# Low-rank input products split into tiles of 32 columns and 128 tokens on four groups of output partitions

**Trace summary.** How to read it: one execution, slowest core, us unless ns; L and a number is a source line. 1 busy time by engine, 2 the same in 40 slices (tenths; PEclk the granted TensorE clock), 3 DMA queues, 4 the chain that set the end, 5 groups by cost and what they waited for, 6 DMA issues and landing times.

```text
span 2426.8 us, 49004 instructions
## 1 busy us (share of the span) xinstructions
PE 2387.5 (98%) x20321; PEld 2259.6 (93%) x20321; DVE 1531.6 (63%) x1885; ACT 1211.5 (50%) x1593; POOL 17.0 (1%) x33
## 2 busy tenths in 40 slices
PE   9999999989999999999999999999999999999998
PEld 9999899989998899999999999999999888999886
DVE  7587578656774455657789885655855444455445
ACT  5587464264554456754654345365444333444343
POOL 0000000000000000000000000000000000000000
PEclk9999999999999999999999999999999999999999
DMA  9455566305556654575466565565666666666664
GB/s 273 122 175 176 166 183 183 115 26 171 179 166 191 189 160 154 156 228 157 148 183 180 165 186 162 182 190 153 191 199 175 190 184 190 183 185 186 186 187 147
DMA packets 216553, 419.83 MB, mean 173 GB/s; under 512 B 17056, under 2 KB 19440, under 8 KB 215648
## 3 DMA queue, kind: packets, MB, share of 16 engines
q1 hardware_dynamic: 207520, 397.98, 54.5%
q0 software_dynamic: 2560, 10.59, 1.5%
q10 hardware_dynamic: 6288, 8.56, 1.3%
HBM read 410.80 MB, written 6.29 MB: 172 GB/s over the span
## 4 chain that ended last, share of the span: by engine, by line
PE 93%; DVE 4%; ACT 1%; issue 1%; DMA 0%; DVEq 0%; SPq 0%; ACTq 0%
PE ps L494 28%; PE ps L495 28%; PE ps L496 28%; PE ps L711 3%; DVE wlo L360 1%; PE ps L719 1%; PE ps L626 1%; PE ps L640 1%; ACT whi L356 1%; PE ps L942 0%; DMA regions<-in_xT 0%; PE ps L728 0%; DVE act_lo L2178 0%; PE ps L957 0%; PE ps L1016 0%
## 5 line engine op out<-in xcount | busy, mean ns | idle before, releaser
L360 DVE TENSOR_TENSOR wlo<-wraw,whi 128x1024 fp32r<-128x1024 f32 x752 | 917.5, 1224 | 812.5 <-ACT whi L356 811.2
L356 ACT ACTIVATE whi<-wraw 128x1024 fp32r<-128x1024 f32 x752 | 793.7, 1059 | 1065.8 <-PE ps L496 1045.9
L494 PE MATMUL ps<-act_hi,whi 128*128 128x256 f32 (+2 forms) x4480 | 1277.5, 285 | 11.8 <-DVE act_lo L2178 6.9
L495 PE MATMUL ps<-act_lo,whi 128*128 128x256 f32 (+2 forms) x4480 | 1263.0, 282 | 0.0
L496 PE MATMUL ps<-act_hi,wlo 128*128 128x256 f32 (+2 forms) x4480 | 1262.0, 282 | 0.0
L494 PEld LDWEIGHTS ps<-act_hi,whi 128*128 128x128 f32 x4480 | 844.8, 189 | 17.8 <-issue 9.6
L495 PEld LDWEIGHTS ps<-act_lo,whi 128*128 128x128 f32 x4480 | 847.2, 189 | 1.1
L496 PEld LDWEIGHTS ps<-act_hi,wlo 128*128 128x128 f32 x4480 | 845.0, 189 | 0.0
L495 PE MATMUL ps<-wlo,regions_r 128*128 128x512 f32 x512 | 203.1, 397 | 0.0
L496 PE MATMUL ps<-whi,regions_r 128*128 128x512 f32 x512 | 203.1, 397 | 0.0
L494 PE MATMUL ps<-whi,regions_r 128*128 128x512 f32 x512 | 203.1, 397 | 0.0
(11 more groups left out here) (357 smaller groups left out, 1496.6 us busy)
## 6 DMA issues: line engine op xcount, KB each, us to landing
wraw<-in_a_w_in SPq DMA_DIRECT2D x128, 512.0 KB, 3.7
wraw<-in_w_up SPq DMA_DIRECT2D x128, 512.0 KB, 3.8
wraw<-in_w_down SPq DMA_DIRECT2D x128, 512.0 KB, 3.7
wraw<-in_w_in SPq DMA_DIRECT2D x112, 512.0 KB, 3.7
wraw<-in_b_w_qg SPq DMA_DIRECT2D x64, 512.0 KB, 3.9
wraw<-in_a_w_out SPq DMA_DIRECT2D x32, 512.0 KB, 3.8
wraw<-in_w_k_shared SPq DMA_DIRECT2D x32, 512.0 KB, 3.8
wraw<-in_w_v_shared SPq DMA_DIRECT2D x32, 512.0 KB, 3.7
```

The lines of the kernel that those rows point to most:

```text
L356: nc.scalar.activation(whi[:, q % RING], wraw[:, q % RING], ACT.Copy).then_inc(hi_ready, 1)
L360: nc.vector.tensor_tensor(wlo[:, q % RING], wraw[:, q % RING], whi[:, q % RING].bitcast(F32), ALU.subtract).then_inc(lo_ready, 1)
L494: mm(o, hi_s, hi_m, start=first, stop=False, skip_group_check=True)
L495: mm(o, hi_s, lo_m, start=False, stop=False, skip_group_check=True)
```

**Old kernel.**

| what | value |
|---|---|
| median of the runs | 2427.9 us |
| span of the profiled execution | 2426.8 us |
| execution time of the fastest and slowest run | 2426.98, 2429.16 us |
| TensorE matmuls busy | 2387.5 us (98%) |
| VectorE busy | 1531.6 us (63%) |
| ScalarE busy | 1211.5 us (50%) |
| share of TensorE in the chain that ended last | 93% |
| low-rank input products (L626), records | 64, from 44.6 to 73.8 us |

**Task.**

```python
xw = x + xx * mu_lora[0]
xa = x + xx * mu_lora[1]
w_log = -softplus(-(w0 + tanh(xw @ w1) @ w2)) - 0.5     # w1: 2048 x 96, w2: 96 x 2048
a = sigmoid(a0 + (xa @ a1) @ a2)                        # a1: 2048 x 96, a2: 96 x 2048
```

**Change tried.** The 96 columns of each product are split into three parts of 32 and the 256 tokens into two halves of 128, which gives twelve matmuls per tile of input channels where there were two. They go in three units of four; the four of a unit write to output partitions 0, 32, 64 and 96. The fourth of each unit holds a part of the second product's first half in the partitions that were free. One semaphore signal is given per tile of input channels. ScalarE takes the second product over in four copies; three of them move 32 partitions.

```diff
+        LOW_RANK = [[(0, b, 0) for b in range(3)] + [(1, 0, 0)], [(0, b, 1) for b in range(3)] + [(1, 1, 0)],
+                    [(1, b, 1) for b in range(3)] + [(1, 2, 0)]]
+        LOW_RANK_OPENS = [(0, b) for b in range(4)] + [(2, b) for b in range(3)]
+
+        def low_rank_at(unit, b):
+
+            bank_, at = (7, unit) if b == 3 else (7, 0) if unit == 2 else (6, unit)
+            return ps[32 * b:32 * b + 32, bank_, at * P:(at + 1) * P]
...
+            row4 = lambda b: slice(32 * b, 32 * b + 32)
...
                     pe.wait_ge(S["xa_ready"], 2 * k + 2)
-                    for i in range(2):
-                        m_ = mm(ps[0:LORA, 6 + i, 0:T], w1s[:, i, k, :], xa[i][:, k, :], start=k == 0, stop=k == KT - 1)
-                        m_.then_inc(S["lora_z"], 1)
+                    for unit in range(3):
+                        for b in range(4):
+                            i, part, half = LOW_RANK[unit][b]
+                            m_ = mm(low_rank_at(unit, b), w1s[:, i, k, row4(part)], block(xa[i][:, k, :], half),
+                                    start=k == 0 and (unit, b) in LOW_RANK_OPENS, stop=k == KT - 1, skip_group_check=True)
+                    m_.then_inc(S["lora_z"], 1)
...
-                    act.wait_ge(S["lora_z"], 2 * KT)
+                    act.wait_ge(S["lora_z"], KT)
                     st.do(a(hw[0][0:LORA, :], ps[0:LORA, 6, 0:T], ACT.Tanh), sig["lora_h"])
-                    st.do(a(hw[1][0:LORA, :], ps[0:LORA, 7, 0:T], ACT.Copy), sig["lora_h"])
+                    st.do(a(hw[1][0:LORA, P:T], ps[0:LORA, 7, 0:P], ACT.Copy))
+                    for part_ in range(3):
+                        st.do(a(hw[1][32 * part_:32 * part_ + 32, 0:P], low_rank_at(part_, 3), ACT.Copy), sig["lora_h"] if part_ == 2 else None)
```

**Predicted.** TensorE was taken as the bound: 10.4 to 11.9 us of overlapped low-rank records plus about 3.8 us of switching gave 14.2 to 15.7 us against 13.9, 0.3 to 1.8 us more, hence 2428.8 us, range 2425.5 to 2437.5.

**Outcome.** New time over old: 1.0026, so close to no change.

The changed kernel takes 2433.19 us (median of 7 runs, 2430.13 to 2436.06), the kernel before 2427.31 us beside it. The ratio is 1.0026, with a 95% interval from 1.0016 to 1.0035: about 6 us slower. The profiled execution took 2436.06 us, the slowest of the seven, so its trace shows more loss than the median; its span is 2434.3 us.

The account below looks back on a forecast made before the run.

Parts of the forecast that it names:

- the low-rank blocks and their switches: Second k group on TensorE: 10.4 to 11.9 us of records plus about 3.8 us of switching, against 13.9 us before.
- the likeliest class, within 0.2%: Whole kernel: time within 0.2% of the kernel before, chance 0.73.
- a rival at 2438 us: Low-rank blocks: 128-row column groups overlap only in pairs, 24.3 us in all; slower by over 0.2% had chance 0.24.
- Almost fourfold overlap: Low-rank blocks: four 32-column groups overlap, 24 records of 27 to 31 ns, 0.65 to 0.74 us per tile.
- A cost of 0.3 us for each of the twelve blocks: Low-rank blocks: changing between full array and its parts, about 3.8 us over twelve blocks.
- ScalarE's copies: Three additional small copies, about 0.8 us, ending before the second low-rank product needs them.

**Why the forecast held in its direction and missed one term.**

**Main cause.** The changed kernel is about 6 us slower, ratio 1.0026, mainly because its 320 additional matmul records move the places where TensorE stops for its next instructions, in a stage of small products some 400 us behind the edited lines. With the kernel before left as it was, except that 64 records were added elsewhere, which gives the same offset within 128 records, the time rose by as much: 1.0024 (1.0015 to 1.0033). With the change and 64 records more, so that the offset was that of before again, it was 1.0004 (0.9995 to 1.0013). A delay of 0.87 us in the kernel before, by two spare matmuls with only four records more, gave 0.9997 (0.9988 to 1.0006).

**The step that failed.** The forecast gave 2428.8 us, with 2425.5 to 2437.5 us as its range and a small loss as the likeliest case. It added up the low-rank blocks and their switches, "0.3 to 1.8 us more", and took this for the whole. The term for the longer instruction stream was missing. It was worth some 5 us, so the outcome is in the range but not in the likeliest class, within 0.2%. That it is in the range is luck: the range reached so far up to take in a rival at 2438 us that did not happen.

**Its terms for the blocks held.** Almost fourfold overlap, at 27 to 31 ns a record: measured 26 ns, 0.63 us for a tile instead of 0.87. A cost of 0.3 us for each of the twelve blocks: measured 0.37 us. The sum of these, 8 blocks of 1.00 us and 4 of 1.63 us, is 14.5 us against 13.9 us; in the trace the matmuls behind the blocks lag 0.40 us more than those ahead, or 0.68 us without a delay of 0.28 us at the first block that only this one trace with the old blocks has. The Trainium skill, TensorEngine Tiling (Array Packing), Key Properties, says that a change of the tiling mode drains TensorE; the 0.37 us that a block costs, whether it has one tile or two, agrees, though no run separates a drain from other fixed costs of a block.

**The named rival did not happen.** It was that column groups with 128 rows overlap only in pairs, which would have cost 1.28 us a tile and ended at 2438 us. The tile cost 0.63 us. The time is slower for another reason.

**ScalarE's copies** were put at about 0.8 us more and off the path. They ran from 76.2 to 77.4 us, and the second low-rank products, from 81.1 us on, waited for nothing.

**How the shift costs time.** From 480 to 560 us TensorE runs products on 64x64 parts of the array, where a record takes 15 to 30 ns at the full clock. There it stops for "issue" (the profile shows nothing that it waits for) at places that are 128 matmul records, or nearly a multiple of that, apart: in all eight traces, with and without the change, they lie 40 to 45 records behind a multiple of 128, whatever product stands there. The instruction queue moved 144 packets with 2.36 MB before, 16.4 KB each, and at the nine stops of the kernel before a packet had begun 2.3 to 2.9 us before TensorE went on. The Trainium skill, Runtime: NRT & Kernel Launch, Instruction fetch mechanics, has blocks of 256 instructions in 16 KiB; 128 matmuls with their 128 weight loads and the packets' size agree. It calls the cost of a boundary mostly hidden; in this stage it is not, with stops of up to 1.7 us before and 3.2 us after, and here the measurement decides. In both kernels one packet fell due while a 1 MB transfer moved. Before, it began 2.1 us after TensorE had passed the boundary ahead, and TensorE stood for VectorE meanwhile, until 538.44 us, so it cost nothing. With the new offset the packet was needed in the middle of a run of products. It began at 539.05 us, 3.9 us after TensorE had passed the boundary ahead (1.0 us with the transfer moved away), TensorE stood 3.2 us there, and the granted clock was 0.55 and 0.60 in the two stretches of 4 us from 540 us on, against 1.00 before. The stage became 3.86 us longer in the trace, of the lag of 7.55 us at the end; 1.5 us are already taken off there, which the kernel before lost to a low clock of its own near 558 us.

**How much of it is this one stop.** With that transfer moved some 11 us later, the changed kernel had a stop of 0.46 us at the same record, a clock of 1.00, and a ratio of 1.0017 (1.0008 to 1.0026) instead of 1.0026 (1.0016 to 1.0035): about 2 us, with intervals that overlap. (The traces alone would show more, for the profiled execution of the changed kernel was the slowest of its seven, and that with the later transfer all but the fastest of its eleven.) The kernel before with the later transfer kept its time, 1.0000 (0.9991 to 1.0009). With the offset of before and the later transfer together the changed kernel had 1.0010 (1.0001 to 1.0019), between 1.0004 with that offset alone and 1.0017 with the later transfer alone, and clear of neither. So the offset is shown to be the cause of the larger part, the long stop with its low clock to be one way in which it acts, and of the other 3.8 us some 0.7 us is the blocks' own price and the rest is in part open.

**Also open.** Of the profiled execution's lag 0.97 us arose ahead of the first low-rank block, where nothing was edited. Another 1.5 us arose near 677 us and 0.9 us near 1150 us, in stretches with a lower granted clock. From 668 to 700 us the clock was 0.95 in three of the four traces with the change (1.00 in the one with the later transfer alone) and 1.00 in all four without it. From 1140 to 1200 us it was 0.94 in three of the four with the change (0.97 in the one with the old offset and the later transfer) and 0.97 in all four without. Near 1150 us each of the four traces with the change lost 0.4 to 1.7 us, whatever its offset, and those of the three edited kernels without it at most 0.1 us. So a part of the loss seems to go with the change itself and not with the offset; with one trace of each kernel that is not shown. Between the two traces with the later transfer, with the change and without it, the lag of 3.7 us is 0.1 us ahead of the low-rank blocks, 0.7 us in them, 1.4 us in the 64x64 stage and 1.4 us near 1150 us (worked out). Why the clock falls for longer there is open.

**What to carry to other kernels.**

A change that adds instructions to an engine's stream also moves every later place at which the engine fetches the next ones. Where a dense stage follows, with records of some 20 ns, that can outweigh the change itself: look for "issue" stops a fixed number of records apart, and compare kernels at the same offset (here by cutting a few products in two) before the edited lines are blamed or praised. Small products on separate parts of the array overlap well, but each block of them pays for its switch, so few large blocks are better than many small ones.

**What the runs showed of the hardware.**

- Four 128x32 groups with 128 moving columns each ran a float32 record every 26 ns, about four times the rate of one alone (some 107 ns a record, an estimate: half of the 213 ns measured for 256 columns). A block of them between matmuls on the full array cost 0.37 us on top, with one tile or two.
- Adding 64 matmul records to the kernel before, at a cost of 0.45 us in their own place, made it 6 us slower (2434.59 against 2428.56 us); adding the same 64 to the changed kernel made it faster, from a ratio of 1.0026 to 1.0004.
- A stop of 2.9 or 3.2 us in the 64x64 stage came with about 7 us at half the clock (a mean of 0.55 and 0.60, or 0.67 and 0.50, in two stretches of 4 us), in both kernels that had one; "issue" stops of at most 1.7 us in the same stage did not bring it.
- No instruction packet began during a 1 MB transfer on another queue until its last 0.1 to 0.6 us, in all eight traces (at 536.65 us of 533.3 to 536.9 us before, at 539.05 us of 535.5 to 539.3 us after).
